# The z gate's pair: second weight tile requested in two halves, fifth product and first sum moved forward

**Profile.** How to read it: one execution, slowest core, us unless ns; L and a number is a source line. 1 busy time by engine, 2 the same in 40 slices (tenths; PEclk the granted TensorE clock), 3 DMA queues, 4 the chain that set the end, 5 groups by cost and what they waited for, 6 DMA issues and landing times.

```text
span 901.7 us, 21071 instructions
## 1 busy us (share of the span) xinstructions
PE 884.3 (98%) x9164; PEld 505.1 (56%) x9164; DVE 523.5 (58%) x979; ACT 195.4 (22%) x395; POOL 53.1 (6%) x78
## 2 busy tenths in 40 slices
PE   8999999979999999999999999999999999999997
PEld 7888754435745454446555555555555555555543
DVE  4666868974686886965534354343434444445357
ACT  1314200012426651243111111111111111111122
POOL 2011200122100000020000000000000000000010
PEclk9999999979999999999999999999999999999999
DMA  8744889763151438978999999999999999999951
GB/s 241 263 171 142 218 225 293 197 210 129 59 185 33 157 101 338 380 312 326 406 419 422 422 422 421 422 421 423 422 422 422 422 422 422 422 422 422 414 204 49
DMA packets 70227, 275.53 MB, mean 306 GB/s; under 512 B 11513, under 2 KB 15210, under 8 KB 45354
## 3 DMA queue, kind: packets, MB, share of 16 engines
q1 hardware_dynamic: 68154, 268.68, 75.7%
q0 software_dynamic: 2016, 6.29, 3.8%
q10 hardware_dynamic: 16, 0.00, 0.0%
HBM read 269.99 MB, written 1.84 MB: 301 GB/s over the span
## 4 chain that ended last, share of the span: by engine, by line
PE 94%; DVE 2%; issue 1%; ACT 1%; DMA 0%; POOL 0%; DVEq 0%; ACTq 0%
PE bank L1562 25%; PE bank L1084 23%; PE bank L1543 13%; PE bank L1199 9%; PE bank L1513 5%; PE bank L1526 5%; PE bank L1671 2%; PE bank L1061 2%; PE bank L1153 2%; PE bank L1582 1%; PE bank L1471 1%; PE bank L1482 1%; PE bank L1301 1%; PE bank L1399 1%; ACT arena L778 1%
## 5 line engine op out<-in xcount | busy, mean ns | idle before, releaser
L1562 PE MATMUL bank<-arena 128*32 128x256 f32 x4096 | 227.2, 379 | 0.3 <-DVE arena L2293 0.3
L1562 PEld LDWEIGHTS bank<-arena 128*32 128x32 f32 x4096 | 132.8, 110 | 100.5 <-issue 18.5
L1084 PE MATMUL bank<-arena 128*128 128x512 f32 x344 | 156.9, 606 | 6.5 <-issue 6.5
L1543 PE MATMUL bank<-arena 128*32 128x512 f32 x1024 | 116.5, 595 | 0.5 <-ACT arena L991 0.5
L1084 PEld LDWEIGHTS bank<-arena 128*128 128x128 f32 x344 | 64.8, 193 | 83.3 <-issue 83.0
L1199 PE MATMUL bank<-actT,arena 128*128 128x256 f32 x352 | 78.2, 380 | 0.0
L1199 PEld LDWEIGHTS bank<-actT,arena 128*128 128x128 f32 x352 | 65.9, 190 | 9.1 <-issue 0.4
L989 ACT ACTIVATE arena<-bank 128x256 f32<-128x256 f32 x32 | 12.3, 383 | 267.9 <-PE bank L1562 267.9
L2344 DVE COPY arena<-bank 128x512 f32<-128x512 f32 x32 | 22.1, 691 | 81.9 <-PE bank L1543 81.9
L2329 DVE SCALAR_TENSOR_TENSOR arena<-arena,gslot,bank 128x256 f32<-128x256 f32 x32 | 15.4, 480 | 90.0 <-ACT arena L989 90.0
L1084 PE MATMUL bank<-arena,actT 128*128 128x512 f32 x144 | 65.1, 596 | 0.0
(11 more groups left out here) (330 smaller groups left out, 1023.9 us busy)
## 6 DMA issues: line engine op xcount, KB each, us to landing
arena<-in_we_gate SPq DMA_DIRECT2D x32, 2048.0 KB, 17.3
arena<-in_we_up SPq DMA_DIRECT2D x31, 2048.0 KB, 18.5
arena<-in_we_down SPq DMA_DIRECT2D x29, 2048.0 KB, 17.5
arena<-in_w_in SPq DMA_DIRECT2D x17, 2048.0 KB, 11.1
arena<-in_we_down SPq DMA_DIRECT2D x6, 1024.0 KB, 7.9
arena<-in_w_in SPq DMA_DIRECT2D x4, 1024.0 KB, 10.2
arena<-in_w_branch_gdn SPq DMA_DIRECT2D x2, 2048.0 KB, 7.7
arena<-in_w_branch_fox SPq DMA_DIRECT2D x2, 2048.0 KB, 8.3
```

Source lines behind the costliest of these rows:

```text
L1084: ins = t.matmul(o[:, :], lhs[:, c, :], rhs[:, c, :], start=fresh and c == 0, stop=c == HC - 1, skip_group_check=not fresh)
L1543: ins = t.matmul(bank[4 + j][i * CAP:i * CAP + CAP, :], hidT[:, c, i * CAP:i * CAP + CAP], d_in[s][:, i % 2, c * D + WT * j:c * D + WT * j ...
L1562: ins = t.matmul(bank[4][i * CAP:i * CAP + CAP, m * DE:m * DE + DE], xg[:, c, i * CAP:i * CAP + CAP], gu_in[s][:, m, i % 2, c * DE:c * DE ...
```

**Starting point.**

| | us |
|---|---|
| median of 3 runs (902.13 to 904.01) | 903.79 |
| profiled execution | 903.43 |
| its span | 901.7 |
| TensorE busy | 884.3 (98%) |
| VectorE busy | 523.5 (58%) |
| ScalarE busy | 195.4 (22%) |
| TensorE's longest wait | 6.5 |

**Task.**

```python
proj = jnp.einsum('bsd,de->bse', rms_norm(h, norm_mix[i]), w_in[i])
gdn_qkv, gdn_z, gdn_a, gdn_b, fox_qkv, fox_f, merge = split_cols(proj, IN_SPLITS)
...
lower = jnp.where(strict, beta[..., :, None] * kk * decay, 0.0)
a_mat = lower + jnp.eye(C, dtype=f32)
sol = lax.linalg.triangular_solve(a_mat, rhs, left_side=True, lower=True, unit_diagonal=True)
...
o_a = rms_norm(o_a, gdn_norm[i]) * jax.nn.silu(gdn_z.reshape(B, S, GDN_HEADS, GDN_DV).astype(f32))
```

**Modification.** SyncE requests the low half of z's second tile when the slot is free, then does the boxes, then requests the high half. VectorE makes z's first sum between the joins of the pair before, having waited for the low half alone, and waits for the high half at the third sum. TensorE does z's fifth product right after the first, and each later product of z but the seventh and fourth moves one place forward among the inverse's products. ScalarE's copy of the fifth product, and the order of the banks, follow. The semaphore `first_loaded` is renamed and used a second time.

```diff
-    g += [... ("cT", "z.A", "P5", "z.C", "X5", "V5", "P6.0", "P6.1", "z.B")]
+    g += [... ("cT", "z.A", "z.C", "P5", "X5", "V5", "z.B", "P6.0", "P6.1")]
...
+                if t == W_PAIRED + 2 * Z_ + 1:
+                    sp.dma_start(wring[t % A_SLOTS][:, LO, :], view[:, LO, c0:c0 + WT]).then_inc(part_loaded, 16)
+                    unbox_inverses()
+                    sp.dma_start(wring[t % A_SLOTS][:, HI, :], view[:, HI, c0:c0 + WT]).then_inc(w_loaded[t % A_SLOTS], 16)
+                    return
                 sp.dma_start(wring[t % A_SLOTS], view[:, :, c0:c0 + WT]).then_inc(w_loaded[t % A_SLOTS], 16)
...
-                if t == W_PAIRED + 2 * Z_ + 1:
-                    unbox_inverses()
                 load(t)
...
             keep(Z_, 0)
+            keep(Z_, 1)
             halves("P5", lambda rows_, q: p5[rows_, :, :], BLK, 1.0)
-            keep(Z_, 1)
...
             product(Z_, 1)
+            product(Z_, 5)
             pe.wait_ge(xv_loaded, 16 * 2 * NB)
             corner32("P5", ...)
-            product(Z_, 5)
+            product(Z_, 2)
             wait_drained(pe, "P5")
             corner32("X5", ...)
             corner32("V5", ...)
-            product(Z_, 2)
+            product(Z_, 6)
             wait_drained(pe, "X5")
             for j in range(2):
                 corner64(f"P6.{j}", ...)
-            product(Z_, 6)
+            product(Z_, 3)
             wait_drained(pe, "V5")
             for j in range(2):
                 wait_drained(pe, f"P6.{j}")
                 corner64(f"V6.{j}", ...)
-            for k in (3, 7, 4):
+            for k in (7, 4):
                 product(Z_, k)
...
                 if k == 1:
                     for i in range(2):
                         tile = W_PAIRED + 2 * p + i
-                        dve.wait_ge(w_loaded[tile % A_SLOTS], 16 * (tile // A_SLOTS + 1))
+                        if (p, i) == (Z_, 1):
+                            dve.wait_ge(part_loaded, 32)
+                        else:
+                            dve.wait_ge(w_loaded[tile % A_SLOTS], 16 * (tile // A_SLOTS + 1))
                     ins = v.tensor_tensor(wdif[p], b01, b00, ALU.add)
                 if k == 3:
+                    tile = W_PAIRED + 2 * p + 1
+                    dve.wait_ge(w_loaded[tile % A_SLOTS], 16 * (tile // A_SLOTS + 1))
                     dve.wait_ge(t_made, sums_made(p, 1))
...
             fox_squares(0, 0)
             join(F4_, 3)
+            weight_sum(Z_, 1)
+            join(F4_, 7)
+            join(F4_, 4)
             dve.wait_ge(geg, 2)
...
             v.tensor_tensor(q1, q1, ...).then_inc(scaled, 1)
             v.tensor_tensor(k0, k0, ...).then_inc(scaled, 1)
-            join(F4_, 7)
-            join(F4_, 4)
             fox_squares(0, 1)
-            weight_sum(Z_, 1)
             weight_sum(Z_, 3)
```

More of the change, by code:

```diff
@@ L88, in bank_fills @@
         g += [(b, SIDE_BANKS) for b in beside]
-    g += [(name, ALL_BANKS) for name in ("cT", "z.A", "P5", "z.C", "X5", "V5", "P6.0", "P6.1", "z.B")]
+    g += [(name, ALL_BANKS) for name in ("cT", "z.A", "z.C", "P5", "X5", "V5", "z.B", "P6.0", "P6.1")]
     g += [("V6.0", (0,)), ("V6.1", (1,))]
@@ L300, in program @@
         router_loaded = sem("router_loaded")
-        first_loaded = sem("first_loaded")
+        part_loaded = sem("part_loaded")
         consts = sem("consts")
@@ L475, in load @@
                     sp.dma_start(wring[0][:, :, 0:P], view[:, :, c0:c0 + P]).then_inc(early_loaded, 16)
-                    sp.dma_start(wring[0][:, :, P:S], view[:, :, c0 + P:c0 + S]).then_inc(first_loaded, 16)
+                    sp.dma_start(wring[0][:, :, P:S], view[:, :, c0 + P:c0 + S]).then_inc(part_loaded, 16)
                     sp.dma_start(wring[0][:, :, S:WT], view[:, :, c0 + S:c0 + WT]).then_inc(w_loaded[0], 16)
@@ L1205, in _ @@
                         close(ins, "rrow")
-                        pe.wait_ge(first_loaded, 16)
+                        pe.wait_ge(part_loaded, 16)
                     if (c2, i) == (1, 0):
```

**Effect.** The edit saved 1.0% of the run time.

The changed kernel takes 894.21 us (median of 4 runs, 893.78 to 894.51), the kernel before 903.39 us (902.13 to 904.01): a ratio of 0.990, 95% interval 0.9887 to 0.9913, so 9.2 us less. The profiled execution took 894.35 us with a span of 892.6 us; TensorE's busy time is 880.9 us (99%), where it was 884.3 us.

The account below looks back on a forecast made before the run. The prediction took TensorE to bound this stretch, with one stop. Removing the 6.47 us stop and 2.7 us of slow matmuls gave 9.2 us less: 894.6 us, 8 in 10 between 893.0 and 897.8.

Parts of the forecast that it names:

- the two terms: TensorE's idle time of 6.47 us plus 2.7 us from the slow matmuls after it, forecast as 9.2 us less.
- The 6.47 us stop: TensorE idles 6.47 us after the 32x32 products, awaiting the pair's first weight sum; forecast to go entirely.
- The 2.7 us of the slow product: Eight matmuls after the stop take 6.43 us against 3.70 us before it; forecast to win back 2.7 us.
- The low half in time: Second tile's low half, requested about 172.97, lands by about 178; VectorE's first sum ends near 183.1, before TensorE needs it.
- Boxes and high half in time: High half lands by 190; 32x32 products come 3.6 us later, covering boxes delayed a little by the low half.
- strongest way to the other side: Boxes wait for low half, high half late: TensorE stops twice, 5.5 us each, kernel 906 us; slower given 0.03.
- No cost from ScalarE's order and the banks, nothing given back later: Small moves on ScalarE and in the banks cost nothing; no later wait on weights takes the gain back.

**Why the prediction was right.**

**The main cause.** The fifth product of the pair waited for a weight sum that waited for a tile, and that tile was requested only at 184.37 us, behind the round trip of the inverse's 32x32 blocks through DRAM (the boxes). Requesting its low half at 172.99 and making the sum at 180.52, before TensorE needs it, removes TensorE's stop of 6.47 us and the 2.7 us that the product behind it lost at the lower clock. Measured from the first product of the pair to the transposes behind it, TensorE needs 215.56 - 183.41 = 32.15 us, and needed 224.97 - 183.58 = 41.39 us: 9.2 us less, the sum of the two terms. The kernel went from 903.39 to 894.21 us. Early request and early sum are both needed for the whole gain: the early request alone, with every order as before, gave 897.2 us; the orders alone, with the tile requested as before, 904.8 us; the early request with the new TensorE order but the sum in its old place, 898.9 us. Neither of the other two parts is needed by itself: with the request whole in place of halved the kernel took 894.0 us, and with TensorE's old order put back 894.9 us (one of its four executions took 897.9 us, with a stop of 1.39 us further on that the changed kernel does not have).

**The 6.47 us stop.** The prediction had TensorE's one stop in this stretch, ahead of the fifth product, go. Right: the fifth product starts at 186.95 us, right behind the first.

**The 2.7 us of the slow product.** The prediction took the 6.43 us of the eight matmuls behind the stop, against 3.70 us before it, as a further 2.7 us to be won. Right. In the kernel before the granted clock was 0.50 from 191 to 199 us, the lower of its two levels (1.2 and 2.4 GHz), after the stop that began at 188.4; in the changed kernel it is 1.00 throughout this stretch and the product takes 3.60 us. From the kernel before (stretch and its length in us, then busy us of each engine, granted clock, DMA share, GB/s):

```profile
191.00:195.00 4.00, 0.12 (x1) 0.15 (x1) 2.48 (x2) 0.00 (x0) 2.79 (x1) 0.50 1.06 390
195.00:199.00 4.00, 4.00 (x5) 1.70 (x6) 4.00 (x3) 0.00 (x0) 0.00 (x0) 0.50 0.54 196
```

The Trainium skill, page "TensorE: Matmul & The Clock Gate", section "HAM oscillation — how this bites in real kernels", says that waits for transfers between products let the clock fall, so that the next products start slow. The trace agrees: 6.43 us for eight matmuls after the stop, 3.70 us before it.

**The low half in time.** The prediction had it land by about 178 us and the sum made from about 180.8 to 183.1. Right: it landed at 178.1, and the sum ran from 180.52 to 182.80 without a wait.

**Boxes and high half in time.** Right. The prediction had the high half land by 190 us; it landed at 189.8, 0.7 us before the third sum, the first that needs it. For boxes delayed by the low half, it counted on the 32x32 products, which read them, coming 3.6 us later than before. That cover was not needed: the last box landed at 186.6 us, where it had landed at 186.3, and with TensorE's old order put back and the rest of the change kept, the 32x32 products started at 187.3 us without a stop. With the whole tile ahead of the boxes the cover was used: the last box landed only at 188.9 us, the products started at 190.7, and the kernel took 894.0 us. So the strongest way to the other side, boxes held up behind weights until TensorE stops twice for 906 us, did not come about.

**No cost from ScalarE's order and the banks, nothing given back later.** Right for the changed kernel: the stretches behind the change hold the same busy times and traffic in the same lengths. The banks do carry a dependence that the argument passed over. With the new orders and the tile requested as late as before, the fifth product also waited for the join that frees its bank, and started 0.75 us after the sum's end; in the kernel before it started 0.1 us after it. In the changed kernel that join is done by 184.0 us, 3 us before the fifth product.

**What to carry to other kernels.**

When one transfer queue issues in program order, look for a request that stands behind a round trip it doesn't depend on, and compare when its buffer came free (here 173 us) with when it was requested (184 us). Bringing the data early is half of it: the engine that turns the data into an operand must also do so before the consumer arrives, and with the old TensorE order the same early request was worth 5.7 us with the sum in its old place and 8.3 us (903.18 - 894.85) with it moved. Price a stop of TensorE with the slow product behind it, 6.5 + 2.7 us here, and before splitting a transfer to spare another, check whether the other has slack. That slack can come from another part of the same change: here the whole tile ahead of the boxes cost nothing with the 32x32 products at 190.7 us, but the last box landed at 188.9, and with the old TensorE order these products start at 187.3. So the halving and the new TensorE order could each be dropped alone; dropping both was not run, and an estimate from these times is a stop of about 1.6 us.

**What the runs showed of the hardware.**

How long a stop is does not by itself decide whether the clock falls. With the request in halves alone, after a stop of 1.95 us behind 1.2 us of 32x32 products, the next eight matmuls took 3.67 us at a granted clock of 1.00 in the profiled execution; two of that kernel's other three executions had a lower mean clock, 0.996 and 0.997. With the sum in its old place, after a stop of 3.08 us, they took 5.07 us. But with TensorE's old order put back, after a stop of only 1.39 us behind about 2 us of 32x32 products, they took 5.40 us at a mean clock of 0.63.

In both kernels that had the early request with the old TensorE order, TensorE stopped before the last four of the 128 small products X5 and V5, for 0.66 us (orders all as before) and 1.39 us (sum moved forward), with no releaser in the profile. In the kernel before, with the same order and the late request, it did not stop there. The traces show one thing beside it: a transfer of 16 KB on a queue that the profile calls "q8 instruction", near these products in each of the seven kernels. Where TensorE stopped, this transfer ran from 194.08 to 195.19 us and from 192.98 to 194.11 us, and the last four products started 1.33 and 1.42 us after its end. Where TensorE did not stop, they started 1.34 us after its end in the changed kernel (195.82 to 197.16) and later than that in the four others, 4.9 us after it in the kernel before. That fits products that wait for their instructions. No run moved this transfer, so the cause is argued and not shown.
